# S5 products on the whole TensorE array instead of on quarters of it

### What does this kernel compute?

```python
def s5_ssm(u, ...):              # u: (256 tokens, 64 groups x 16 channels)
    ...
    bu_re = jnp.einsum('blgc,gpc->blgp', uf, bb_re)
    bu_im = jnp.einsum('blgc,gpc->blgp', uf, bb_im)
    ...
    _, _, xr, xi = lax.associative_scan(combine, (a_re_t, a_im_t, bu_re, bu_im), axis=1)
    y = (jnp.einsum('blgp,gcp->blgc', xr, c_re)
         - jnp.einsum('blgp,gcp->blgc', xi, c_im)
         + d_skip * uf)
```

### Which lines change?

Each S5 product takes the whole array. The pads grow from 128 to 512 columns (allocated as 640, so that a stride of 160 puts tile q into columns 128q + 32q), which makes each q a 128x128 matrix that is zero outside its 32 channels. Each block has eight transposes instead of two, and VectorE copies 1024 columns of turned B instead of 256. The product with B is eight matmuls over all 128 rows into two contiguous PSUM places; the product with C is eight matmuls into all 128 output rows, accumulated in one sum. VectorE's clearing of the pads ahead of the stage grows with them.

```diff
--- before.py
+++ after.py
@@ -527,9 +527,8 @@
         Bb = [alloc(512).rearrange("p (i c) -> p i c", i=32) for _ in range(3)]
         lr, li, ld = alloc(32), alloc(32), alloc(32)
         dt, mag, ang, k2, sn, cs_, are, aim, den, cr, ci_, tA, tB, tC = [alloc(32) for _ in range(14)]
-        pads = [alloc(128) for _ in range(4)]
-        BT = alloc(256).rearrange("p (z c) -> p z c", z=2)
-        bu = psum[:, 2048:4096].rearrange("p (q z t) -> p z q t", q=4, z=2)
+        pads = [alloc(640) for _ in range(4)]
+        BT = alloc(1024).rearrange("p (z i c) -> p z i c", z=2, i=4)
         phases, MM = [[[alloc(1024).rearrange("p (i t) -> p i t", i=4) for _ in range(2)] for _ in range(2)]
                       for _ in range(2)]
         Z1, Z2 = [alloc(1024).rearrange("p (i t) -> p i t", i=4) for _ in range(2)]
@@ -1169,27 +1168,26 @@
                     ps = pe.take("s5.bt", j, of=(2, 3))
                     pe.wait_ge(("s5.padb", j))
                     for z in range(2):
-                        pe.tr(ps[:, 128 * z:128 * z + 128], pads[z], event=("s5.bt", j) if z else None)
+                        for q in range(4):
+                            pe.tr(ps[:, 512 * z + 128 * q:512 * z + 128 * q + 128], pads[z][:, 128 * q:128 * q + 128],
+                                  event=("s5.bt", j) if z and q == 3 else None)
 
                 def b_times_u(j):
-                    for z in range(2):
-                        pe.take("s5.bu", j, z, of=(2, 3))
+                    br_, bi_ = [pe.take("s5.bu", j, z, of=(2, 3)).rearrange("p (i t) -> p i t", i=4) for z in range(2)]
                     pe.wait_ge(("s5.btc", j), ("ev.u.c", j // 4))
-                    for z in range(2):
-                        for q in range(4):
-                            pq = slice(32 * q, 32 * q + 32)
-                            pe.mm(bu[:, z, q, :], BT[pq, z, :], uT[pq, j, :], True, True,
-                                  event=("s5.bu", j) if z and q == 3 else None)
+                    for q in range(4):
+                        pe.mm(br_[:, q, :], BT[:, 0, q, :], uT[:, j, :], True, True)
+                        pe.mm(bi_[:, q, :], BT[:, 1, q, :], uT[:, j, :], True, True,
+                              event=("s5.bu", j) if q == 3 else None)
 
                 def y_of(j):
                     ps = pe.take("s5.y", j, of=(2, 3))
                     M1, M2 = MM[j % 2]
                     pe.wait_ge(("s5.m", j), ("s5.padc", j))
-                    for z, m in enumerate((M1, M2)):
-                        for q in range(4):
-                            pq = slice(32 * q, 32 * q + 32)
-                            pe.mm(ps[pq, 0:256], pads[2 + z][:, pq], m[:, q, :], z == 0, z == 1,
-                                  event=("s5.y", j) if z and q == 3 else None)
+                    for q in range(4):
+                        pe.mm(ps[:, 0:256], pads[2][:, 128 * q:128 * q + 128], M1[:, q, :], q == 0, False)
+                        pe.mm(ps[:, 0:256], pads[3][:, 128 * q:128 * q + 128], M2[:, q, :], False, q == 3,
+                              event=("s5.y", j) if q == 3 else None)
 
                 turn_b(0)
                 b_times_u(0)
@@ -2178,7 +2176,7 @@
                     v.wait_ge(("s5.bt", j))
                     if j:
                         v.wait_ge(("s5.bu", j - 1))
-                    v.copy(BT, v.bank("s5.bt", j)[:, 0:256].rearrange("p (z c) -> p z c", z=2), event=("s5.btc", j))
+                    v.copy(BT, v.bank("s5.bt", j).rearrange("p (z i c) -> p z i c", z=2, i=4), event=("s5.btc", j))
                     v.free("s5.bt", j)
 
                 def gelu(j):
@@ -2201,7 +2199,7 @@
                 for j in range(8):
                     CC, SS = phases[j % 2]
                     M1, M2 = MM[j % 2]
-                    br_, bi_ = bu[:, 0], bu[:, 1]
+                    br_, bi_ = [v.bank("s5.bu", j, z).rearrange("p (i t) -> p i t", i=4) for z in range(2)]
                     v.wait_ge(("s5.bu", j), ("s5.phases", j))
                     if j > 1:
                         v.wait_ge(("s5.y", j - 2))
```

### What does the profiler show before the change?

The page is one execution under the profiler, slowest core; times in us unless marked ns, Lnnn a source line. Parts: engine busy times, 40 slices in busy tenths (PEclk is TensorE's granted clock), DMA queues, the critical chain, the costliest instruction groups (busy, mean ns, idle before and its releaser), DMA issues.

```text
span 3126.8 us, 42398 instructions
## 1 busy us (share of the span) xinstructions
PE 2943.7 (94%) x18154; PEld 2098.8 (67%) x18154; DVE 1552.9 (50%) x1879; ACT 837.6 (27%) x926; POOL 231.1 (7%) x239
## 2 busy tenths in 40 slices
PE   8999999999999999999999999879999998999898
PEld 6778777999887733333333333267758888998886
DVE  5675544574556513223222222257997554444755
ACT  4532223444433311011011110110001333444443
POOL 2001110000000000000000000035540000100100
PEclk9999998999998999999999999989999999999999
DMA  7653321455564699999999999844444465888553
GB/s 239 192 166 91 94 77 60 130 169 177 189 222 147 223 414 425 425 425 425 425 425 425 425 425 426 361 150 129 138 131 128 135 179 124 201 190 184 128 169 135
DMA packets 218362, 728.66 MB, mean 233 GB/s; under 512 B 16755, under 2 KB 19489, under 8 KB 167863
## 3 DMA queue, kind: packets, MB, share of 16 engines
q1 hardware_dynamic: 212935, 705.65, 64.4%
q0 software_dynamic: 4144, 18.14, 1.7%
q10 hardware_dynamic: 1088, 2.10, 0.2%
HBM read 720.28 MB, written 2.11 MB: 231 GB/s over the span
## 4 chain that ended last, share of the span: by engine, by line
PE 62%; DVE 19%; DMA 12%; ACT 4%; issue 1%; POOL 1%; DVEq 0%; SPq 0%; ACTq 0%
PE psum L137 60%; DVE t L287 13%; DMA t<-in_w_up 12%; ACT t L258 3%; DVE t L298 2%; DVE t L306 1%; POOL t L332 1%; PE psum L143 1%; DVE t L273 1%; ACT t L260 1%; DVE t L302 1%; DMA t<-t 0%; DVE t L310 0%; ACT L258 0%; ACT L260 0%
## 5 line engine op out<-in xcount | busy, mean ns | idle before, releaser
L137 PE MATMUL psum<-t,t 128*128 128x256 f32 (+10 forms) x17124 | 2857.9, 378 | 130.6 <-DVE t L287 77.7
L137 PEld LDWEIGHTS psum<-t,t 128*128 128x128 f32 (+6 forms) x17124 | 2016.2, 174 | 932.8 <-issue 555.4
L287 DVE TENSOR_TENSOR t<-t,t 128x1024 fp32r<-128x1024 f32 (+6 forms) x686 | 822.2, 1199 | 494.8 <-ACT t L258 449.3
L258 ACT ACTIVATE t<-t 128x1024 fp32r<-128x1024 f32 (+7 forms) x523 | 530.7, 1015 | 861.8 <-PE psum L137 572.6
L287 DVE TENSOR_TENSOR t<-t,psum 128x1024 f32<-128x1024 f32 (+3 forms) x258 | 238.2, 923 | 742.4 <-PE psum L137 446.0
L258 ACT ACTIVATE t<-psum 128x1024 f32<-128x1024 f32 (+4 forms) x278 | 213.8, 769 | 1385.4 <-PE psum L137 1280.7
L332 POOL TENSOR_TENSOR t<-t,t 128x1024 f32<-128x1024 f32 (+8 forms) x117 | 174.9, 1495 | 569.4 <-DVE t L287 423.0
L287 DVE TENSOR_TENSOR t<-psum,t 128x1024 f32<-128x1024 f32 (+6 forms) x117 | 101.1, 864 | 116.3 <-PE psum L137 85.9
L143 PE MATMUL psum<-t,t 128*128 128x128 f32 (+1 forms) x518 | 81.2, 292 | 32.0 <-DVE t L298 18.2
L143 PEld LDWEIGHTS psum<-t,t 128*128 128x128 f32 (+1 forms) x518 | 60.2, 147 | 71.2 <-issue 40.9
L83 POOL DMA_DIRECT2D t<-in_s_lr x1 | 0.6, 574 | 1185.0 <-DVE t L310 1185.0
(11 more groups left out here) (66 smaller groups left out, 219.8 us busy)
## 6 DMA issues: line engine op xcount, KB each, us to landing
t<-in_w_gate SPq DMA_DIRECT2D x128, 1024.0 KB, 16.9
t<-in_w_up SPq DMA_DIRECT2D x128, 1024.0 KB, 18.4
t<-in_w_down SPq DMA_DIRECT2D x128, 1024.0 KB, 17.4
t<-in_w_in SPq DMA_DIRECT2D x160, 512.0 KB, 3.6
t<-in_w_in_odd SPq DMA_DIRECT2D x128, 512.0 KB, 5.6
t<-in_w_in_even SPq DMA_DIRECT2D x96, 512.0 KB, 3.8
t<-in_w_out SPq DMA_DIRECT2D x32, 512.0 KB, 4.6
t<-in_w_pg SPq DMA_DIRECT2D x32, 512.0 KB, 4.6
```

What stands on the lines that cost most here:

```text
L137: ins = self.e.matmul(o, l, r, start=start, stop=stop, skip_group_check=True)
L258: self.put(self.e.activation(o, i, f, scale=scale), event)
L287: self.put(self.e.tensor_tensor(o, a, b, op), event)
```

### How fast was the old version?

| | |
|---|---|
| time, median of 3 runs | 3128.54 us (3128.33 to 3128.65) |
| profiled execution | time 3128.54 us, span 3126.8 us |
| TensorE matmul busy | 2943.7 us (94%) |
| VectorE busy | 1552.9 us (50%) |
| ScalarE busy | 837.6 us (27%) |
| GpSimd busy | 231.1 us (7%) |
| chain that ended last | TensorE 62%, VectorE 19%, DMA 12%, ScalarE 4% |

### Faster or slower?

The changed kernel takes 3160.06 us (median of 4 runs, 3157.51 to 3161.36) against 3128.6 us (4 runs, 3128.33 to 3129.68). The ratio is 1.01 with a 95% interval of [1.0087, 1.0114]: slower by 27 to 36 us. All twelve executions of the changed kernel on record lie between 3153.55 and 3166.20 us. The profiled execution took 3162.33 us, its span is 3160.6 us, 33.8 us over that of before; what follows is read from this one execution of each kernel.

The account below looks back on a forecast made before the run. TensorE, nearly level with VectorE, was to set the pace: 45 us over eight blocks, less about 6 and some 2 us of waits, plus 1 to 2 us of clearing, about 40 us. Forecast 3169 us, between 3158 and 3180.

Parts of the forecast that it names:

- TensorE and VectorE run nearly level in this stage, and TensorE's longer block becomes the pace: S5 blocks: TensorE takes 30.3 us a block, VectorE a little longer in some; after the change TensorE sets the pace.
- TensorE's block grows by 5.7 us, 4.8 us of it from the products and 0.9 us from six transposes: TensorE's S5 block: 32 full instead of quarter records and six more transposes take it from 30.3 to 36 us.
- About 8 us come off in waits that TensorE had anyway: TensorE's waits for VectorE: about 6 us come off five waits, some 2 us off the wait ahead of block 1.
- The larger clearing of the pads costs 1 to 2 us: Ahead of the S5 stage: clearing the larger pads adds 1 to 2 us, as an estimate.
- The sum, 40 us: Whole kernel: 45 us over eight blocks, less the waits, plus the clearing, makes it about 40 us slower.
- The strongest way to the other side, that quarter matmuls do not really overlap and their short busy times are an artefact: S5 products: eight full matmuls cost what eight quarter ones did, time near 3130 us; within 0.2% had chance 0.02.

### Why the prediction had the cause right and the sum too large

The main cause of the slowdown (3128.6 to 3160.06 us, ratio 1.01 [1.0087, 1.0114]) is that the two S5 products gave up the packing, in which four 32-row or four 32-column matmuls run at once on separate quarters of TensorE's array. With the products packed again, and the larger pads, eight transposes and larger copies kept, the kernel took 3134.27 us, against 3129.35 us of the kernel before beside it: 3134.27 - 3129.35 = 4.9 us are left, and about 26 of the 31.5 us are the packing. With the small matmuls kept but all put on one quarter the kernel took 3166.16 us, 235 and 227 ns a record instead of 74 and 67 ns: it is the overlap that was lost, and small matmuls are not cheap by themselves. (In the product with C the matmuls put on one quarter share their output rows too, and no run tells the one from the other; in the product with B only the rows of the array are shared.) The Trainium skill, "TensorEngine Tiling (Array Packing)", section "Key Properties", states that different tiles of the array can load weights and multiply in parallel. The trace agrees for the matmuls, with 74 and 67 ns on four quarters against 235 and 227 ns on one. The Trainium skill, "TensorEngine Tiling (Array Packing)", section "Theoretical Speedup", gives up to 4x for a dimension of at most 32. Here it was 225 / 74 = 3.0 and 225 / 67 = 3.4 against a full record's 225 ns in the kernel before.

The predicted 3169 us lie 9 us above the measured time, which is only 2 us inside the lower end of the predicted range, 3158 us; three of the twelve executions lie under that end. Point by point:

- **TensorE and VectorE run nearly level in this stage, and TensorE's longer block becomes the pace.** Right. Before, VectorE set a block at 32.14 us and TensorE had 30.27 us of work in it; after, TensorE sets it at 35.41 us and VectorE waits for it (15.3 us in six waits for the product with C). But VectorE's block was not longer "in some blocks": in all six between its first and its last it is 32.1 us.
- **TensorE's block grows by 5.7 us, 4.8 us of it from the products and 0.9 us from six transposes.** A little too large: 5.14 us, of which 0.7 us are transposes (30.96 against 30.27 us with the products packed) and the remaining 4.4 us the products. The prediction took a full record at up to 225 ns, a mean over a window that holds stretches at lower clock; with the quarter records at 2.3 us a block, the measured 4.4 us leave (4.4 + 2.3) / 32 = 0.21 us for each, as an estimate.
- **About 8 us come off in waits that TensorE had anyway.** Nearly right: TensorE's waits for VectorE's copies in the stretch went from 4.1 + 6.4 us to 2.3 + 1.4 us, 6.8 us less. That TensorE's first microseconds were free shows in the runs with one part each: the product with C made full alone adds 2.31 us to TensorE's block, the side of B alone 2.84 us, together 5.15 us as in the whole change, but the stretch from the first turn of B to the attention scores grew by 9.0 and 11.2 us alone and by 29.6 us together.
- **The larger clearing of the pads costs 1 to 2 us.** This step failed: it cost nothing that shows. VectorE's timeline, first of the kernel before, then of the changed one (the clearing, and what follows it on VectorE):

```profile
2058.47 0.94 DVE L283 MEMSET t<- 128x128 f32 x4 [0.19 <-DVE t L298]
2064.22 0.42 DVE L294 TENSOR_SCALAR t<-psum 128x256 f32<-128x256 f32 x1 [4.80 <-PE psum L137]
```

```profile
2063.70 0.59 DVE L283 MEMSET t<- 128x640 f32 x1 [0.30 <-DVE t L298]
...
2066.08 0.59 DVE L283 MEMSET t<- 128x640 f32 x1 [0.20 <-DVE t L283]
2069.38 0.42 DVE L294 TENSOR_SCALAR t<-psum 128x256 f32<-128x256 f32 x1 [2.71 <-PE psum L137]
```

  Four clearings went from 0.94 us to about 3.0 us with their gaps, and the wait for TensorE behind them went from 4.80 to 2.71 us. The clearing began 5.2 us later than before, behind code in which the kernels do not differ, and what follows it is still 5.2 us later, and not more. The prediction had not looked at what VectorE does next.
- **The sum, 40 us.** Too large by a quarter; its own terms give 38 to 39 us. Eight blocks at 5.14 us are 41.1 us; 6.8 us come off in waits. A further 4.5 us, which the prediction did not have, lies in TensorE's clock: before, TensorE's work in block 1, block 5 and the tail was stretched by about 3.0, 1.6 and 1.6 us at granted clocks of 0.91, 0.95 and 0.97 (the last an estimate, 3% of 54.0 us), and after by 1.7 us in block 1 alone. 41.1 - 6.8 - 4.5 = 29.8 us, against 29.6 us measured from the first turn of B to the attention scores. In blocks 1 and 5 the lower clock cost the kernel before no time, as VectorE's blocks stayed at 32.1 us: it filled time that TensorE had to spare, and that would else have stood as waits. So the waits, from which the prediction took TensorE's spare time, showed too little of it. In the tail, where TensorE ended last, it did cost time. TensorE's last 208 records there, first in the kernel before, then in the kernel with the products packed again, whose clock was 1.00:

```profile
2345.82 39.76 PE L137 MATMUL psum<-t,t 32*128 32x256 f32 x208 [1.84 <-DVE t L273]
```

```profile
2355.56 38.08 PE L137 MATMUL psum<-t,t 32*128 32x256 f32 x208 [1.99 <-DVE t L273]
```

  So the 29.6 us are, by the engine that sets the pace, about 19.4 us over the six VectorE blocks that went from 32.1 to 35.4 us (192.84 to 212.20 us in all), 9.0 us from there to the scores, and the rest, 1.2 us, at the start. What lowers the clock in one block and not in another is open: with all small matmuls on one quarter a block without any idle time of TensorE had 0.91 too.
- **The strongest way to the other side, that quarter matmuls do not really overlap and their short busy times are an artefact.** Refuted: with the same small matmuls all on one quarter a record was busy for 235 and 227 ns, and the kernel took 3166.16 us.

### What carries over to other kernels?

Busy time per record shows overlap when it is set against that of another shape: all matmuls here run into one another, a full record with 225 ns busy against 387 ns from start to end, but the 32-row ones had 74 against 410 ns, as they shared the array. Padding them with zeros to the full array cost about the ratio of the two busy times, three, even though the number of products stayed. Where two engines run nearly level, compute the block of each and take the larger: parts of a change that each fill the spare time of the engine that waits do not add up, so measure them together. The waits alone can show too little of that spare time, as here, where TensorE ran some of its blocks at a lower clock. Look at what the engine waits for next before charging it for extra work.

### What did the runs show of the hardware that was not expected?

A 32-row or 32-column matmul that stays on one quarter was no cheaper here than a full one, rather dearer. With all of them on one quarter, TensorE's groups by shape in a block at a granted clock of 1.00 (busy us, mean ns of one, idle before):

```profile
L137 PE MATMUL psum<-t,t 128*128 128x256 f32 x128 | 28.1, 380 | 0.0
L137 PE MATMUL psum<-t,t 128*32 128x256 f32 x17 | 4.0, 380 | 0.0
L137 PE MATMUL psum<-t,t 32*128 32x256 f32 x16 | 3.7, 380 | 0.0
```

That is 235 and 231 ns a small record against 220 ns a full one. This block, with only two transposes, and a block with the eight full products of each kind and eight transposes took the same 35.41 us, so that the small records carry some 0.02 us more each as a mean (0.7 us over 32). Whether the records themselves take it or the change from one shape to another is not shown.

A lower clock of TensorE cost nothing where TensorE was not the pace: in the kernel before, the block at 0.91 had 33.23 us of TensorE instead of 30.27 us, and VectorE's blocks stayed at 32.1 us. A mean of 0.91 means that part of the block ran at the lower of the two levels, 1.2 instead of 2.4 GHz (the granted clock was 0.50 from 2139.61 to 2143.00 us); TensorE had waited 4.1 us for VectorE right ahead of that block.
